# Where a head's last projection is copied, and how many projections of the next head run before its level products

### What does this kernel compute?

```python
qh = jax.nn.silu(q)
log_f = jnp.log(lb + (1.0 - lb) * jax.nn.sigmoid(fz))
k = (1.0 - lb) * jax.nn.sigmoid(-fz)
...
b = jnp.cumsum(lc, axis=2)
inter = jnp.einsum('zhtk,zhkv->zhtv', qc * jnp.exp(b), state)
decay = jnp.exp(jnp.where(mask, b[:, :, :, None, :] - b[:, :, None, :, :], -jnp.inf))
att = jnp.einsum('zhtk,zhsk,zhtsk->zhts', qc, kc, decay)
out = inter + jnp.einsum('zhts,zhsv->zhtv', att, vc)
...
oh = rms_norm(oh, g_hg_norm) * jax.nn.silu(og)
```

### What was edited?

ScalarE copies the last unit (7) of the next head right after the squares of the current head's output, and ahead of the next head's start; before, this copy came after the start. The normaliser's logarithm and exponential (lines 1042 and 1044) stay behind the start. The start now waits for all eight copies. TensorE projects unit 3 together with units 0 to 2, ahead of the diagonal product; before, it came after the product of level 1. Units 0 and 1 now both wait until all eight copies of the head before are over.

```diff
         def head_unit(pe, h, u):
-            pe.wait_ge(s_pev, START + 8 * h + u - 1)
+            if u >= 2:
+                pe.wait_ge(s_pev, START + 8 * h + u - 1)
+            else:
+                pe.wait_ge(s_pev, START + 8 * h)
...
             def start(h):
-                act.wait_ge(s_pev, START + 8 * h + 6)
+                act.wait_ge(s_pev, START + 8 * h + 8)
...
-            def body(h, first, last):
-                start(h)
-                if not first:
-                    act.wait_ge(s_vc, h)
-                    head_unit_copy(act, h, 7)
-                    rstd(h - 1)
+            def body(h, last):
                 if not last:
                     head_unit_copy(act, h + 1, 0)
                     head_unit_copy(act, h + 1, 1)
...
                 act.activation(sqb, bank[6][:, :], ACT.Square).then_inc(s_sqh, 1)
-
-            body(0, True, False)
-            with act.Fori(1, HH - 1) as h:
-                body(h, False, False)
-            body(HH - 1, False, True)
-            rstd(HH - 1)
+                if not last:
+                    head_unit_copy(act, h + 1, 7)
+                    start(h + 1)
+                act.wait_ge(s_sum, h + 1)
+                act.wait_ge(s_ohn, START + h)
+                act.activation(rsd, bank[7][:, :], ACT.Ln, scale=1.0 / P, bias=epsb[:, 0:1]).then_inc(s_rsl, 1)
+                act.wait_ge(s_rsl, h + 1)
+                act.activation(rsd, rsd, ACT.Exp, scale=-0.5).then_inc(s_rsH, 1)
+
+            start(0)
+            with act.Fori(0, HH - 1) as h:
+                body(h, False)
+            body(HH - 1, True)
...
         def hg_tensor(pe):
                 if not last:
-                    for u in range(3):
+                    for u in range(4):
                         head_unit(pe, h + 1, u)
...
-                    if not last and i in (1, 2, 4):
+                    if not last and i in (2, 4):
                         head_unit(pe, h + 1, 3 + i // 2)
```

### What does the profiler show before the change?

How to read it: one execution, slowest core, us unless ns; L and a number is a source line. 1 busy time by engine, 2 the same in 40 slices (tenths; PEclk the granted TensorE clock), 3 DMA queues, 4 the chain that set the end, 5 groups by cost and what they waited for, 6 DMA issues and landing times.

```text
span 2244.2 us, 20150 instructions
## 1 busy us (share of the span) xinstructions
PE 1898.1 (85%) x7320; PEld 1036.9 (46%) x7320; DVE 821.0 (37%) x1438; ACT 505.2 (23%) x779; POOL 363.6 (16%) x400
## 2 busy tenths in 40 slices
PE   6798888888889789999999999999936878888772
PEld 1454545544545566667666644444432333333321
DVE  1444364354354466555566642121330000000003
ACT  2221231231231334443334410000420100000003
POOL 0111011011011064432444400000001000000000
PEclk9898898998898999999999999999958999988996
DMA  6113013013121211111111245350367999999993
GB/s 251 41 38 94 19 56 93 25 50 103 47 74 39 56 38 38 28 47 37 39 45 28 84 176 172 129 167 2 125 243 291 430 429 429 430 430 429 429 413 145
DMA packets 153549, 350.16 MB, mean 156 GB/s; under 512 B 14066, under 2 KB 104395, under 8 KB 140443
## 3 DMA queue, kind: packets, MB, share of 16 engines
q1 hardware_dynamic: 144282, 332.68, 39.3%
q10 hardware_dynamic: 4176, 8.41, 1.1%
q0 software_dynamic: 5040, 8.40, 1.0%
HBM read 346.09 MB, written 13.32 MB: 160 GB/s over the span
## 4 chain that ended last, share of the span: by engine, by line
PE 60%; DMA 17%; DVE 10%; issue 6%; ACT 4%; POOL 2%; SPq 0%; DVEq 0%; ACTq 0%; POOLq 0%
PE bank L617 11%; PE bank L474 5%; PE bank L1968 5%; DMA arena<-in_w_up_dram 5%; PE bank L1486 4%; DMA arena<-in_w_gate_dram 4%; PE bank L671 4%; PE bank L1098 4%; PE bank L479 3%; PE bank L1505 3%; PE bank L1488 2%; PE bank L1158 2%; PE bank L1986 2%; PE bank L694 2%; PE bank L470 2%
## 5 line engine op out<-in xcount | busy, mean ns | idle before, releaser
L617 PE MATMUL bank<-stay,arena 128*128 128x512 f32 (+1 forms) x704 | 251.9, 518 | 24.8 <-DVE arena L783 22.6
L1968 PE MATMUL bank<-arena 128*64 128x512 f32 x832 | 204.1, 648 | 47.5 <-DMA arena<-in_w_up_dram 35.2
L617 PEld LDWEIGHTS bank<-stay,arena 128*128 128x128 f32 x704 | 140.0, 200 | 141.9 <-issue 116.5
L474 PE MATMUL bank<-arena 128*128 128x512 f32 x384 | 169.7, 595 | 1.1 <-ACT stay L585 1.1
L1968 PEld LDWEIGHTS bank<-arena 128*64 128x64 f32 x832 | 71.3, 149 | 178.7 <-issue 177.1
L2030 DVE TENSOR_TENSOR arena<-arena,bank 128x512 f32<-128x512 f32 x17 | 11.7, 689 | 329.1 <-PE bank L1968 329.1
L671 PE MATMUL bank<-arena,stay 128*128 128x512 f32 x256 | 121.1, 628 | 0.0
L474 PEld LDWEIGHTS bank<-arena 128*128 128x128 f32 x384 | 72.6, 191 | 86.6 <-issue 86.2
L1986 PE MATMUL bank<-arena 128*64 128x512 f32 x384 | 86.7, 604 | 17.1 <-issue 8.1
L1288 DVE TENSOR_TENSOR arena<-arena 128x256 f32<-128x256 f32 x112 | 72.6, 688 | 71.0 <-ACT arena L1071 65.7
L1486 PE MATMUL bank<-stay,arena 128*128 128x512 f32 x224 | 97.4, 593 | 0.0
(11 more groups left out here) (377 smaller groups left out, 2848.5 us busy)
## 6 DMA issues: line engine op xcount, KB each, us to landing
arena<-in_w_gate_dram SPq DMA_DIRECT2D x26, 2048.0 KB, 25.5
arena<-in_w_up_dram SPq DMA_DIRECT2D x26, 2048.0 KB, 27.9
arena<-in_w_down_dram SPq DMA_DIRECT2D x24, 2048.0 KB, 27.2
arena<-in_w_in_dram SPq DMA_DIRECT2D x64, 512.0 KB, 3.9
arena<-in_w_ada_dram SPq DMA_DIRECT2D x12, 2048.0 KB, 9.9
stay<-in_w_down_dram SPq DMA_DIRECT2D x10, 2048.0 KB, 25.8
stay<-in_w_gate_dram SPq DMA_DIRECT2D x8, 2048.0 KB, 26.0
stay<-in_w_up_dram SPq DMA_DIRECT2D x8, 2048.0 KB, 27.3
```

Source lines behind the costliest of these rows:

```text
L474: mm = pe.matmul(b[:, :], w[:, k, :], src[:, k, 0:LAT], start=(k == 0), stop=(k == KT - 1))
L617: mm = pe.matmul(ps[:, 0:n], w[:, k, :], hT[:, k, o:o + n], start=(k == 0), stop=(k == KT - 1))
L1968: mm = pe.matmul(b[cols, :], xgT[r][:, k, cols], w[u][:, k, :], start=(k == 0), stop=(k == KT - 1))
```

### How fast was the old version?

| what | us |
|---|---|
| time, median of the runs (also the profiled execution's own time) | 2245.97 |
| lowest of the runs | 2242.41 |
| span of the profiled execution | 2244.2 |
| TensorE busy | 1898.1 (85%) |
| VectorE busy | 821.0 (37%) |
| ScalarE busy | 505.2 (23%) |
| GpSimd busy | 363.6 (16%) |
| share of the chain of waits on TensorE | 60% |
| 1010 to 1080 us: TensorE busy / VectorE / ScalarE / GpSimd | 63.17 / 41.98 / 27.60 / 30.60 |

### What was predicted before the run?

The prediction took TensorE as nearly always busy in the heads. About 4 us lost in six heads, up to 2.5 us gained in the first and up to 3.2 us lost in the last made +3 us: 2249 us, range 2236 to 2259 us.

### Faster or slower?

Slower: a run takes 1.1% more time than it did.

The changed kernel took 2270.34 us (median; 2264.95 to 2276.3), against 2246.31 us for the kernel before in the same series: it is 24 us slower. One of the four runs of the kernel before took 10611.14 us; the ratio of the fast runs is 1.0112, 95% interval 1.0095 to 1.013. The forecast was 2249 us, within 2236 to 2259 us.

The account below looks back on a forecast made before the run.

Parts of the forecast that it names:

- about 3 us for the whole kernel: Sum over all heads: about +5 us at most, taken as +3 us because the last head's delay may be partly absorbed.
- the start would move back by 3.2 us: ScalarE's start of a head, behind unit 7 and its copy: from 1050.91 to near 1054.1 us, 3.2 us later.
- the first merge and the level 1 product would move with it: VectorE's first merge, which the level 1 product awaits, moves with the start, from 1079.91 to about 1083.1 us.
- The other way that the forecast named: Waits between VectorE, GpSimd and ScalarE absorb the delay; the 3.96 us hole is won in seven heads, 28 us: 2218 us.
- the second merge would move by as much: VectorE's second merge, ahead of the level 2 product, moves with the start, from 1083.33 to about 1086.5 us.
- would open again ahead of levels 1 and 2: TensorE's 3.96 us hole ahead of level 1, filled by unit 3, opens again ahead of the level 1 and 2 products.
- some 0.7 us lost in each of six heads: Level 2 product on TensorE begins near 1086.5 instead of 1085.81 us; over six heads about 4 us lost.
- without holes as before: TensorE behind the level 2 product: work continues with no idle time, as in the kernel before.
- The first head was to gain 2.5 us: First head: its start isn't delayed, so up to 1085.81 - 1083.33 = 2.5 us are gained.
- The last head was to lose 3.2 us: Last head: it has no unit 3 to move and may lose the 3.2 us of the start's delay.

Follow-up runs that it names:

- two other kernels with the same ScalarE order: The changed kernel with unit 3 put back behind level 1, 2271.74 us; the changed kernel with ScalarE's first pass taken out of the loop, 2264.38 us.
- The late start alone: The kernel before with one wait added, ScalarE's start of a head waiting for TensorE's unit 7 of that head: 2269.62 us, ratio 1.0112.

### Why was the prediction wrong?

The main cause of the loss is that ScalarE's start of a head now waits for TensorE's unit 7. The copy of unit 7 was put ahead of the start, and unit 7, the last of the eight projections of a head, runs on TensorE just when the start used to run on ScalarE. In the traces the start moved 3.46 us later within a head, from 0.91 to 4.37 us after unit 7 begins. A kernel that differs from the one before only by a wait of that start for unit 7 took 2269.62 us, against 2244.38 us beside it: a ratio of 1.0112 (1.0095 to 1.0129), the same as that of the whole change, 1.0112 (1.0095 to 1.013). That the two agree so closely is in part chance: with the wait alone the start came 3.15 us later and not 3.46, and the change has the early unit 3 and a table load besides.

The forecast named this mechanism but put its price at about 3 us for the whole kernel (2249 us), where it is 24 us (2270.34 us). Point by point:

- That the start would move back by 3.2 us held: it moved 3.46 us.
- That the first merge and the level 1 product would move with it held: the product moved 3.46 us, from 29.97 to 33.43 us after unit 7 begins. The other way that the forecast named, that waits between the engines would absorb the delay and the time fall to 2218 us, did not come.
- That the second merge would move by as much was short: it moved 4.03 us. A table load of 1.28 us that the new loop added on ScalarE, and unit 3 in front, together delayed the transposes of the keys and with them ScalarE's exponential of level 2; with either of the two taken out the merge moved 3.46 or 3.45 us, as the start did. With the load taken out of the loop the level 2 product came 0.58 us sooner and the kernel took 2264.38 us.
- That the hole (idle time of TensorE, 3.96 us ahead of the level 1 product) would open again ahead of levels 1 and 2 held, with 1.60 and 2.83 us. A third one, of 2.56 us ahead of unit 2, which waits for the copy of unit 0 behind the late start, was not foreseen. It did not set the levels: without the table load it shrank to 1.13 us, the one ahead of level 1 grew to 3.02 us, and the level 1 product kept its place.
- The step that failed is the sum: "some 0.7 us lost in each of six heads", taken from the start of the level 2 product, with TensorE said to be "without holes as before" behind it. The level 2 product came 1.61 us later, and unit 4, the work behind it, ended 3.28 us later in the same head; the mean over six heads is 18.25 / 6 = 3.04 us. The old start of level 2 was no fair mark. It stood behind the hole and behind the slow work that followed the hole: a level 1 product of 2.08 us and a unit 3 of 4.13 us, where the same work, after the change, took 1.16 and 3.62 us at a granted clock of 1.00. In the changed kernel the last hole stands ahead of level 2, so the slow work comes behind that mark: a level 2 product of 2.07 us in place of 1.05, and a unit 4 of 7.73 us in place of 7.03. From the start of level 2 to the end of unit 4 it was 7.76 us before and 9.43 us after, 1.67 us more; 1.61 + 1.67 = 3.28 us.
- The first head was to gain 2.5 us and gained 0.56 us. It did not have the one hole of 3.96 us from which the forecast worked, but two of 3.42 and 2.78 us, and they became 3.96 and 2.08 us. A later head shows why: with unit 3 in front as the only edit, its hole of 3.96 us became holes of 0.98 and 2.98 us, the same 3.96 us in all, and that kernel took 2242.31 us against 2244.38 us (ratio 0.9992, 0.998 to 1.0005). Unit 3 had stood between two products whose merges followed each other by 3.42 us, and had filled that gap; moved ahead of the first, it left a hole ahead of the second.
- The last head was to lose 3.2 us and lost 6.27 us. Its idle time ahead of the level products grew by 3.2 us as forecast, from 0.96 and 3.17 to 3.22 and 4.11 us. The rest is slower work behind these holes, and that varies: two other kernels with the same ScalarE order had the same two holes there and lost 3.46 and 3.42 us. The late start alone cost it 3.87 us.

Summed by idle time, the forecast would have come out nearer. An estimate from the rows: with the merges 3.2 us later and unit 3 at 3.62 us in front, the hole ahead of level 1 is 3.96 + 3.2 - 3.62 = 3.5 us; with the merges 3.42 us apart and a level 1 product of 1.16 us, the one ahead of level 2 is 2.3 us; together 5.8 us in place of 3.96, 1.8 us a head and not 0.7. Measured it was more. TensorE does the same work in a head, so its loss is the growth of its holes and of its slow stretches. Over five heads its waits for VectorE and ScalarE grew from 19.8 to 34.1 us, 2.9 us a head, against 3.3 us a head by which these five heads grew.

### What carries over to other kernels?

Before an engine's work is put behind another engine's result, look in the timeline at what that engine is doing at that moment: here the copy of unit 7 stood behind 3.7 us of TensorE's work that had overlapped the head's start, and the start heads the chain to every level. When work that fills a hole is moved from one hole to another, sum the engine's idle time over the whole period, the slow stretch after each hole included, and not the position of one instruction that stood behind such a stretch. A wait added to the old order is a one-line test of what a later start costs, and it told the cause from all that was edited beside it.

### What did the runs show of the hardware?

TensorE's granted clock falls behind some of the holes of a head, and how long it stays low varies with the head though the work is the same. Behind the hole of 2.83 us ahead of level 2 it was 0.50. Behind the holes of 2.56 and 1.60 us in the same head it was 1.00: unit 2 took 7.13 us and the level 1 product 1.16 us there. The length of the hole alone does not decide it, as in one of six heads unit 2 took 8.64 us behind the same 2.56 us. The stretch tables (us; then busy time, with the count of instructions, of TensorE, its weight loads, VectorE, ScalarE and GpSimd; then the granted clock, the share of DMA and GB/s) show it before:

```profile
1080.00:1086.60 6.60, 6.60 (x32) 6.06 (x33) 3.31 (x4) 0.59 (x2) 5.67 (x8) 0.78 0.00 0
1086.70:1093.50 6.80, 6.80 (x18) 3.05 (x17) 5.22 (x8) 1.59 (x2) 3.90 (x7) 1.00 0.30 77
```

and after, behind the hole of 2.83 us:

```profile
1093.70:1095.60 1.90, 1.86 (x8) 1.86 (x9) 1.81 (x3) 0.00 (x0) 1.90 (x4) 0.50 0.00 0
```

A clock of 0.50 is the lower of the two levels, 1.2 of 2.4 GHz, and the level 2 product in that stretch took 2.07 us where it takes 1.05 us at the full one. Before, unit 3 behind the hole took 5.74, 4.33, 5.32, 4.13, 5.22 and 5.77 us in six heads, and these heads lasted 67.57, 66.30, 67.25, 66.07, 67.15 and 67.71 us: but for 0.14 us the heads' lengths differ by what unit 3 differs by. The Trainium skill, "TensorE: Matmul & The Clock Gate", in Part 1 on the HAM clock gate, has it that the throttled rate is the default and activity releases it; the trace agrees, with 0.50 behind the hole of 2.83 us and, before, 1.00 in the stretch of unit 4, after the level 1 product, unit 3 and the level 2 product had run.

The added table load was not in the edit. It appeared when the loop's first pass was taken into the loop, ahead of the first ScalarE instruction of the loop (line 489, a copy), and went when the first pass was taken out again. The likely reason is that the loop is entered with the table of the logarithm in place and comes back to its head with that of the exponential; this was argued from the order of the code, not tried by itself. The Trainium skill, "ScalarE activation tables: per-element evaluation and per-set limits", in its section on table sets in the compiler and the runtime, has it that the loads are placed block by block; the two runs agree, with 1.28 us a head in one and none in the other.
